# Encoder trunk on one core: order of high and low products, a third weight buffer, reordered copies and sums

## The diff under test

1. **Order of products (PE).** `row_products` is split into `high_products` (four matmuls of a row block) and `low_products` (two). `unit`, `unit_rows` and `half_unit` issue the high products of all their row blocks first, then the low ones. The wait at the start is for `hi_ready` instead of `lo_ready`; the wait for `lo_ready` stands between the high and the low products.
2. **Third weight buffer.** Unit `c_open` + 2 of the odd layer's out projection gets buffers of its own (`whi_c`, `wlo_c`); its `hi` no longer waits for the end of unit `c_open`. On ACT `weights(8, 2)` moves ahead of `out_hi(6)` and `take_g(7)`; on DVE `low(8, 2)` moves ahead of `out_lo(6)`, and the two halves of `levels(7)` stand around `part(0)`.
3. **First FFN (DVE), turns 1 to 4.** The eviction and `lo` come ahead of `t_lows` and `t_diff` instead of behind them.
4. **Odd layer's heads (ACT).** `weights(h, 2)` comes behind `rstd(h - 2)` and `turned(h - 1)` instead of ahead of them.
5. **First out projection (DVE).** `add_square(6)` moves ahead of `lo(uy + 5)` and `output_read(7)`, `add_square(7)` ahead of `lo(uy + 6)`.
6. **Last FFN (PE).** Three rows of the second unit come ahead of `mean_square` instead of one.

The diff, cut to its core:

```diff
@@ -246,6 +246,10 @@
         COB = place("COB", [2, KT, T], w, FR)
         COH, COL = COB[:, 0], COB[:, 1]
         CM = scan_memory("c_", w[0], 1)
+        w = [CM["end"]]
+        whi_c, wlo_c = place("whi_c", [KT - 1, P], w, FR), place("wlo_c", [KT - 1, P], w, FR)
+        own_unit = plan["c_open"][0] + 2
+
         end_unit = plan[f"{FFNS[-1][0]}_down{len(GROUPS) - 1}"][0]
 
         def kept(u):
@@ -254,11 +258,15 @@
 
         def high_of(u):
 
-            return KW[:, u - end_unit - WHOLE, 0] if kept(u) else whi[u % 2]
+            if kept(u):
+                return KW[:, u - end_unit - WHOLE, 0]
+            return whi_c if u == own_unit else whi[u % 2]
 
         def low_of(u):
 
-            return KW[:, u - end_unit - WHOLE, 1] if kept(u) else wlo[u % 2]
+            if kept(u):
+                return KW[:, u - end_unit - WHOLE, 1]
+            return wlo_c if u == own_unit else wlo[u % 2]
 
         PD = ctx.enter_context(nc.psum_tensor("PD", [P, 4, 512], F))
         PM = ctx.enter_context(nc.psum_tensor("PM", [P, 4, 512], F))
@@ -648,7 +656,7 @@
 
                 if kept(ps):
                     act.wait_ge(S["unit_done"], end_unit + 1 + CREDIT)
-                else:
+                elif ps != own_unit:
                     hold("act", S["unit_done"], 4 * i + (ps - 1 + CREDIT))
                 A(high_of(ps)[:, 0:k, :], raw[ps % 4][:, 0:k, :], ACT.Copy).then_inc(S["hi_ready"], 1)
 
@@ -1338,10 +1346,13 @@
                         gate_logits(h)
                     if gla and h >= 2:
                         rstd(h - 2)
-                    weights(h, 2)
-                    if not gla and h >= 2:
+                    if gla:
+                        weights(h, 2)
+                    elif h >= 2:
                         rstd(h - 2)
                     turned(h - 1)
+                    if not gla:
+                        weights(h, 2)
                     if gla:
                         decay(h)
                         weights(h, 3)
@@ -1423,9 +1434,9 @@
                 turned(7)
                 far(7)
                 silu_set()
+                weights(8, 2)
                 out_hi(6)
                 take_g(7)
-                weights(8, 2)
                 weights(8, 3)
                 near(7)
                 weights(8, 4)
@@ -1692,9 +1703,10 @@
                     lo(up0 + 2)
                 for b in range(n):
                     k, t = FT * f + b // 2, b // 2
-                    if 0 < b < 5:
+                    late_parts = f == 0 and 0 < b < 5
+                    if 0 < b < 5 and not late_parts:
                         t_lows(f, b - 1)
-                    if b < 4:
+                    if b < 4 and not late_parts:
                         t_diff(b)
                     if b == 0:
                         dve.wait_ge(S["rs_ready"], e)
@@ -1711,6 +1723,10 @@
                         dve.sem_inc(S["act_made"], 1)
                     if 0 < b < n - 2:
                         lo(up0 + b + 2)
+                    if late_parts:
+                        t_lows(f, b - 1)
+                        if b < 4:
+                            t_diff(b)
                     if b < 4:
                         t_rest(f, b)
                     if b == 4:
@@ -2079,13 +2095,13 @@
             add_square(j - 2)
             output_gate(j - 1)
             part(3)
+            add_square(j - 1)
             lo(uy + 5)
             output_read(j)
-            add_square(j - 1)
             output_gate(j)
             part(4)
+            add_square(j)
             lo(uy + 6)
-            add_square(j)
             part(5)
             lo(uy + 7)
             norm(4)
@@ -2212,9 +2228,9 @@
                         dve.wait_ge(S["o_copied"], j + 1)
                         TT(m["sq"][:, 0, :], m["sq"][:, 0, :], m["sq"][:, 1, :], ALU.add).then_inc(S["squares_added"], 1)
 
-                def levels(j):
-
-                    for g in range(2):
+                def levels(j, gs=range(2)):
+
+                    for g in gs:
                         dve.wait_ge(S["level_psum"], LV * (j + g0) + 5 + 3 * g)
                         for i in range(3):
                             src = PM[:, 2 + g, 160 * i:160 * i + 160].rearrange("p (c t) -> p c t", c=NC + 1)
@@ -2396,10 +2412,11 @@
                 products(7, 0, LV - 2)
                 step_product(7)
                 out(6)
+                low(8, 2)
                 out_lo(6)
-                levels(7)
+                levels(7, [0])
                 part(0)
-                low(8, 2)
+                levels(7, [1])
                 states(7)
                 part(1)
                 low(8, 3)
@@ -2499,11 +2516,11 @@
         def _(pe):
             mm = pe.matmul
 
-            def row_products(ps, r, x, first, final, before=None):
+            def high_products(ps, r, x, first, before=None):
 
                 out = line(ps)
                 front, rest = out[:, 0:FRONT], out[:, FRONT:T]
-                hi, lo = high_of(ps)[:, r, :], low_of(ps)[:, r, :]
+                hi = high_of(ps)[:, r, :]
                 if before:
                     before(0)
                 mm(front, hi, x[:, 0, r, 0:FRONT], start=first, stop=False)
@@ -2512,25 +2529,34 @@
                     before(1)
                 mm(rest, hi, x[:, 1, r, FRONT:T], start=False, stop=False)
                 mm(front, hi, x[:, 1, r, 0:FRONT], start=False, stop=False)
-                mm(front, lo, x[:, 0, r, 0:FRONT], start=False, stop=final)
-                return mm(rest, lo, x[:, 0, r, FRONT:T], start=False, stop=final)
+
+            def low_products(ps, r, x, final):
+
+                out = line(ps)
+                lo = low_of(ps)[:, r, :]
+                mm(out[:, 0:FRONT], lo, x[:, 0, r, 0:FRONT], start=False, stop=final)
+                return mm(out[:, FRONT:T], lo, x[:, 0, r, FRONT:T], start=False, stop=final)
 
             def unit(ps, i, k, x, before=None, order=None):
 
+                rows = list(order or range(k))
+                hold("pe", S["hi_ready"], 2 * i + (ps + 1))
+                hold("pe", S["pair_read"], 2 * i + (ps - 1 + CREDIT))
+                for q, r in enumerate(rows):
+                    high_products(ps, r, x, q == 0, before and (lambda p: before(p, q)))
                 hold("pe", S["lo_ready"], 2 * i + (ps + 1 + CREDIT))
-                hold("pe", S["pair_read"], 2 * i + (ps - 1 + CREDIT))
-                for q, r in enumerate(order or range(k)):
-                    last = row_products(ps, r, x, q == 0, q == k - 1, before and (lambda p: before(p, q)))
+                for q, r in enumerate(rows):
+                    last = low_products(ps, r, x, q == k - 1)
                 last.then_inc(S["unit_done"], 1)
 
-            def run(name, x, before=None, after_first=None, order=None):
+            def run(name, x, before=None, after_first=None, order=None, ahead=1):
 
                 u0, n, k = plan[name]
                 unit(u0, 0, k, x, before, order)
                 if after_first:
-                    unit_rows(u0 + 1, 0, 1, k, x)
+                    unit_rows(u0 + 1, 0, ahead, k, x)
                     after_first()
-                    unit_rows(u0 + 1, 1, k, k, x)
+                    unit_rows(u0 + 1, ahead, k, k, x)
                     run_rest(name, x)
                 elif n > 1:
                     unit(u0 + 1, 0, k, x)
@@ -2544,10 +2570,14 @@
             def unit_rows(ps, r0, r1, k, x, before=None):
 
                 if r0 == 0:
-                    pe.wait_ge(S["lo_ready"], ps + 1 + CREDIT)
+                    pe.wait_ge(S["hi_ready"], ps + 1)
                     pe.wait_ge(S["pair_read"], ps - 1 + CREDIT)
                 for r in range(r0, r1):
-                    last = row_products(ps, r, x, r == 0, r == k - 1, before and (lambda p: before(p, r)))
+                    high_products(ps, r, x, r == 0, before and (lambda p: before(p, r)))
+                if r0 == 0:
+                    pe.wait_ge(S["lo_ready"], ps + 1 + CREDIT)
+                for r in range(r0, r1):
+                    last = low_products(ps, r, x, r == k - 1)
                 if r1 == k:
                     last.then_inc(S["unit_done"], 1)
 
@@ -2584,13 +2614,15 @@
 
                 m, t0, t1 = end_turns[t]
                 u = end_unit + m
-                pe.wait_ge(S["lo_ready"], u + 1 + CREDIT)
+                pe.wait_ge(S["hi_ready"], u + 1)
                 pe.wait_ge(S["pair_read"], end_unit + t - 1 + CREDIT)
                 for r in range(KT):
-                    hi, lo = high_of(u)[:, r, :], low_of(u)[:, r, :]
+                    hi = high_of(u)[:, r, :]
                     mm(line_of(t), hi, AB[:, 0, r, t0:t1], start=r == 0, stop=False)
                     mm(line_of(t), hi, AB[:, 1, r, t0:t1], start=False, stop=False)
-                    last = mm(line_of(t), lo, AB[:, 0, r, t0:t1], start=False, stop=r == KT - 1)
+                pe.wait_ge(S["lo_ready"], u + 1 + CREDIT)
+                for r in range(KT):
```

(3 more changed lines are left out.)

## What the kernel has to compute

```python
def swiglu(x, w_gu, w_down):
    gate, up = jnp.split(x @ w_gu, 2, axis=-1)
    return (jax.nn.silu(gate) * up) @ w_down

for l in range(DEPTH):
    h = h + 0.5 * swiglu(rms_norm(h, p['norm_ffn1'][l]), p['ffn1_w_gu'][l], p['ffn1_w_down'][l])
    u = rms_norm(h, p['norm_mix'][l])
    if l % 2 == 0:
        m, s_ssm, s_conv, s_gla = mixer_ab(u, ssm0[j], conv0[j], gla0[j], p, j)
    else:
        m, s_h = mixer_c(u, hgrn0[j], p, j, lbs[j])
    h = h + m
    h = h + 0.5 * swiglu(rms_norm(h, p['norm_ffn2'][l]), p['ffn2_w_gu'][l], p['ffn2_w_down'][l])
y = rms_norm(h, p['norm_final'])
```

## Where the time went without the edit

| | |
|---|---|
| time, median of 3 runs | 2327.61 us (2326.52 to 2328.1) |
| the profiled execution, its own time | 2327.2 us |
| its span in the trace | 2325.5 us |
| mean granted TensorE clock | 0.998 |
| PE busy | 2294.0 us, 99% of the span |
| DVE busy | 1720.5 us, 74% |
| ACT busy | 1143.9 us, 49% |
| HBM read and written | 201.41 MB and 5.45 MB |

### One profiled run, no edit

One profiled execution on the slowest core, in us unless ns is written; L12 is line 12 of the kernel. 1 busy time (PEld: TensorE's weight loads), 2 busy tenths in 40 slices (PEclk: granted clock), 3 DMA queues, 4 the chain that ended last, 5 costly groups with the idle time before them and its releaser, 6 DMA issues.

```text
span 2325.5 us, 49874 instructions
## 1 busy us (share of the span) xinstructions
PE 2294.0 (99%) x20579; PEld 2266.2 (97%) x20579; DVE 1720.5 (74%) x2587; ACT 1143.9 (49%) x1769; POOL 14.4 (1%) x50
## 2 busy tenths in 40 slices
PE   8999999999999999999999999999999999999998
PEld 8999999999999999999999999999999999999998
DVE  7767876788577567677867767876888867767885
ACT  6434444676354545343445434444677756424453
POOL 1000000000000000000000000000000000000000
PEclk9999999999999999999999999999999999999999
DMA  4323333332422223333323323332222223323331
GB/s 149 105 77 103 94 96 86 94 119 74 121 71 63 76 82 93 98 92 106 95 82 98 111 75 103 95 94 84 70 71 68 69 74 91 96 82 102 88 107 57
DMA packets 397773, 209.92 MB, mean 90 GB/s; under 512 B 11679, under 2 KB 393750, under 8 KB 397558
## 3 DMA queue, kind: packets, MB, share of 16 engines
q1 hardware_dynamic: 392166, 203.17, 30.7%
q10 hardware_dynamic: 5392, 3.72, 0.5%
HBM read 201.41 MB, written 5.45 MB: 89 GB/s over the span
## 4 chain that ended last, share of the span: by engine, by line
PE 83%; DVE 7%; ACT 4%; DVEq 3%; issue 1%; ACTq 1%; DMA 0%; SPq 0%
PE PD L2509 8%; PE PM L2619 8%; PE PM L2617 8%; PE PD L2514 8%; PE PM L2618 8%; PE PD L2515 8%; PE PD L2513 7%; PE PD L2510 7%; PE PD L2516 7%; PE PD L2619 3%; PE PD L2617 3%; PE PD L2618 3%; DVE wlo L1488 1%; DVE c_xl L2199 1%; DVE c_xl L2175 1%
## 5 line engine op out<-in xcount | busy, mean ns | idle before, releaser
L653 ACT ACTIVATE whi<-raw 128x1024 fp32r<-128x1024 f32 (+3 forms) x231 | 229.1, 992 | 356.7 <-PE PD L2516 350.8
L1488 DVE TENSOR_TENSOR wlo<-raw,whi 128x1024 fp32r<-128x1024 f32 (+3 forms) x233 | 267.3, 1147 | 69.3 <-ACT whi L653 47.9
L2509 PE MATMUL PD<-XB,whi 128*128 128x288 f32 x856 | 262.8, 307 | 2.2 <-DVE wlo L1488 2.0
L2514 PE MATMUL PD<-XB,whi 128*128 128x288 f32 x856 | 252.8, 295 | 0.0
L2515 PE MATMUL PD<-XB,wlo 128*128 128x288 f32 x856 | 252.0, 294 | 0.0
L2513 PE MATMUL PD<-XB,whi 128*128 128x256 f32 x856 | 241.9, 283 | 0.3 <-DVE XB L1526 0.3
L2510 PE MATMUL PD<-XB,whi 128*128 128x256 f32 x856 | 240.0, 280 | 0.0
L2516 PE MATMUL PD<-XB,wlo 128*128 128x256 f32 x856 | 238.3, 278 | 0.0
L2619 PE MATMUL PM<-XT,WL 128*128 128x272 f32 x720 | 208.3, 289 | 0.0
L2617 PE MATMUL PM<-XT,WH 128*128 128x272 f32 x720 | 207.6, 288 | 0.0
L2619 PE MATMUL PM<-XB,WL 128*128 128x272 f32 x720 | 207.6, 288 | 0.0
(11 more groups left out here) (519 smaller groups left out, 6683.7 us busy)
## 6 DMA issues: line engine op xcount, KB each, us to landing
raw<-in_ffn_w_down SPq DMA_DIRECT2D x64, 512.0 KB, 3.8
V<-in_ffn_w_gu SPq DMA_DIRECT2D x60, 512.0 KB, 3.9
V<-in_ffn_w_gu SPq DMA_DIRECT2D x120, 256.0 KB, 4.5
raw<-in_ab_w_in SPq DMA_DIRECT2D x44, 512.0 KB, 3.9
raw<-in_ffn_w_gu SPq DMA_DIRECT2D x32, 512.0 KB, 3.8
raw<-in_c_w_in SPq DMA_DIRECT2D x32, 512.0 KB, 4.0
raw<-in_ffn_w_down SPq DMA_DIRECT2D x32, 384.0 KB, 3.3
VF<-in_ffn_w_gu SPq DMA_DIRECT2D x12, 512.0 KB, 4.6
```

Source lines behind the costliest of these rows:

```text
L653: A(high_of(ps)[:, 0:k, :], raw[ps % 4][:, 0:k, :], ACT.Copy).then_inc(S["hi_ready"], 1)
L1488: TT(low_of(u)[:, 0:k, :], raw[u % 4][:, 0:k, :], high_of(u)[:, 0:k, :].bitcast(F), ALU.subtract).then_inc(S["lo_ready"], 1)
L2509: mm(front, hi, x[:, 0, r, 0:FRONT], start=first, stop=False)
L2514: mm(front, hi, x[:, 1, r, 0:FRONT], start=False, stop=False)
```

## Measured

About level: a run takes 0.26% more time than it did.

The changed kernel takes 2332.76 us (median of 14 runs, 2330.57 to 2336.01), the kernel before 2327.78 us beside it: ratio 1.0026, 95% interval 1.0019 to 1.0033 (the quotient of the two medians is 1.0021, inside the interval). It is slower by 5.0 us; forecast were 2332.2 and a range of 2323 to 2337. The profiled execution took 2332.14 us, its span is 2330.4 us.

What follows compares the result with a forecast made beforehand. PE, busy 99%, was taken to bound the kernel, with 10.5 us of waits bounding the direct gain. Terms +2.7 + 4.2 - 0.9 + 0 - 1.4 = +4.6 gave 2332.2 us, range 2323 to 2337.

Steps and rivals of the forecast that it cites:

- A: First FFN: DVE's new order lengthens a turn from 5.95 to 7.1 us, so its chain and p7 end later, +2.7.
- B: Units whose operand arrives in parts: PE waits with all low products behind; +3.0 in four FFNs, +1.2 second out projection.
- C: First out projection: the last sum of squares comes earlier, so PE's wait for the mean shrinks, -0.9 us.
- the clock pair: Lower clock may vanish behind the mean of y (-1.3) and appear ahead of p7 (+1.3); taken as zero.
- D: Odd layer's heads: moving ACT's weight copies leaves the loop's period at 33.8 us a head, 0.
- E: Odd layer's out projection and last FFN: third buffer -1.1, other waits covered, a later low-part wait against it; net -1.4.
- the 0.4 for the eviction: Odd layer's out projection: with the third buffer PE then waits some 0.4 us for the eviction.
- the order itself: All units: one matmul order being quicker in itself than the other, shown by no row; 1 us either way in the ranges.
- rival c: All units: the wait in mid-unit costs at the junction of high and low products; 25 ns a unit gives 2338; chance 0.15.
- the sign of c: Junction in a unit: the start-to-start step between last high and first low product exceeds 0.13 if the mid-unit wait costs.
- Rivals a and b: First: first FFN and operand parts lose nothing, 2324, chance 0.22. Second: all four waits go, nothing replacing them, 2317, chance 0.08.

## Looking back

### Why the prediction was right, point by point

**A, right, 0.5 short.** The turn was put at 7.1 us and is 7.12; `lo` of the fourth turn was put at 54.6 and stands at 54.89; the chain's end was put at 75.9 and is 76.28. PE lost 3.2 to 3.3 in the executions where the clock held (2.7 forecast), 4.45 where it fell. The place was named a little wrong: it is p6 that waits, for ACT's copy, which the same delay of DVE pushes back, and p7 has little or no wait left. Undoing the order takes the loss away in the stage's offsets, doing it alone brings it.

**B, right in size and place.** 4 x 0.75 and 1.13 measured against 3.0 and 1.2. Going back to rows in these units alone takes it away.

**C, right; the clock pair came out near zero, as taken, in part by luck.** The wait fell by 0.9. The lower clock left the mean of y (1.75 of the 2.65 in the table) and came behind p6 (1.2 to 1.3), about where the prediction named them. Over all traces the first is borne out (it fell behind three of four of the longer stops and none of ten of the shorter ones), the second is a chance (two of the five traces with that stop of 2.2 to 2.3). So such a stretch in one trace should be counted as a chance, whose odds the stop sets, and not as a loss that is there or gone.

**D, zero, as forecast.** The scans of heads 4 and 7 start at 1772.53 and 1873.95 after the change, 33.8 a head as before. That the two traces differ by 1.3 behind the last of them is the place of one stop, and kernels with the heads of before show the same difference.

**E, right in the sum (-1.47 against -1.4), wrong in its parts.** Item 2 of the change gives 0.9 in the changed kernel (1.1 forecast for the buffer), by the split of `levels(7)`; the 0.4 for the eviction is 0.44. Counted from the execution whose stop lies at the third unit, that stop falls by 1.95, part of it by high-first alone. Covering the wait of the mean gives nothing, as the run with row-by-row units shows. The last low part of x is waited for 1.7 where 2 was forecast. That the wall is DVE's chain, which bounded this step, is what the two DVE rows of that run show.

**The mis-sized term: the order itself.** "1 us either way stands in the ranges" was too little. The mean step from one matmul of a unit to the next, with steps above 150 ns left out, is 125.27 ns in the kernel before and 125.53 in the changed one; over some 10,400 steps 2.7 us, of which 1.8 show between the places of the table. It follows the order and not the wait: 125.51 with the wait at the start, 125.20 row by row. The wait in the middle, rival c, is free: from the last high to the first low product the mean step is 132.4 ns in the down projections, as from one row's high products to the next (132.0). The step of over 0.13 that the prediction named as the sign of c was no sign: from high to low product it is 133.6 in the kernel before as well.

**Two readings were off,** without moving the sum. Of the seven waits for low weights two lie in the first FFN (0.84 and 0.33 us), not three. The 664 matmuls of the earlier trace rows are the first of row blocks, of which only every sixth or eighth opens a unit; that a wait passed early costs nothing is shown by the runs, not by that row.

**The sum** came out right partly by chance: the +1.8 between the places of the table, for which the forecast had nothing, stands against the -1.33 between 1650 and 1883 us, for which it had nothing either; and A with its fall of the clock cost 0.45 more than forecast, where C with the fall that left gave 0.45 more. Rivals a and b are excluded by the offsets at A and B.

### What to carry to other kernels

An engine that waits at the start of a unit is not helped by doing more of the unit first if the operand's parts, and not the weights, come last: work that is moved behind a wait is work that the wait delays. A wait that a list on another engine makes is cured in that list; look for its end (here the sums for p7) before moving anything ahead of it. The best kernel here takes the third buffer, with the split of `levels(7)`, and the earlier sums and leaves the order of products and the first FFN's list alone: 0.9980 to 0.9982 of before. Part of that is the clock: the mean granted clock is 0.999 in 26 of the 33 executions of its three forms (three rows ahead, one row ahead, the heads' copies undone), and in 4 of the 55 of the kernel before beside them.

### What the runs showed of the hardware

The same matmuls, 288 and 256 columns in another order, differ by 0.26 to 0.33 ns a step in their mean pace, with no wait between them. Two steps within a row block grow by 2 ns each: between the two matmuls of 256 columns in the high products (116.9 before, 119.0 after) and between the two low products (131.8 and 133.8); two others shrink by about 1. Why is left open; no run here varies the order further.

The granted clock falls to its lower level for some 16 matmuls, a loss of 1.2 to 1.7 us, behind a stop of PE in some executions and not in others of the same stop. Behind 2.3 us at p6 it fell in the changed kernel, and did not with its units with parts row by row (that stop, and the stretch with it):

```profile
73.89 0.36 PE L2665 MATMUL PM<-XT,WH 128*128 128x272 f32 x1 [2.28 <-ACT PM L740]
```

```profile
72.50:76.50 4.00, 2.61 (x21) 2.64 (x22) 3.15 (x4) 2.46 (x5) 0.00 (x0) 1.00 0.00 0
```

Counted over the traces of all the kernels here, one execution each:

| stop of PE | traces with it | clock fell behind it |
|---|---|---|
| mean of y, 2.1 to 2.2 us | 4 | 3 |
| mean of y, 1.0 to 1.3 | 10 | 0 |
| p6 of the first FFN, 2.2 to 2.3 | 5 | 2 |
| p6 of the first FFN, 1.1 to 1.2 | 4 | 0 |
| two stops behind the mean of y, 0.6 and 0.8 (high-first, parts of y) | 6 | 3 |
| last low part of x in the last FFN, 1.7 (high-first) | 6 | 2 |
| mean of squares in the last FFN, 1.3 | 3 | 1 |

By these counts a change that lengthens or shortens a stop changes how often the loss comes, and one trace does not show that. It is also much of the spread of whole runs: of the 14 executions of the changed kernel the three with a mean granted clock of 0.999 took 2330.6 to 2330.8 us, the three with 0.997 took 2334.5 to 2336.0.
